# Second norm: the modulation of each token tile split between VectorE and ScalarE, from four banks

**Trace summary.** The page is one execution under the profiler, slowest core; times in us unless marked ns, Lnnn a source line. Parts: engine busy times, 40 slices in busy tenths (PEclk is TensorE's granted clock), DMA queues, the critical chain, the costliest instruction groups (busy, mean ns, idle before and its releaser), DMA issues.

```text
span 894.2 us, 14775 instructions
## 1 busy us (share of the span) xinstructions
PE 868.4 (97%) x5801; PEld 790.8 (88%) x5801; DVE 612.5 (68%) x976; ACT 494.7 (55%) x780; POOL 174.6 (20%) x189
## 2 busy tenths in 40 slices
PE   3899999999999999999999999999999999999998
PEld 3788899988688889999998888899999899999886
DVE  5875678877877687666665546597668666666552
ACT  3543768555657656544444546677765654444431
POOL 1016345565054520000000004271000000000000
PEclk9999999999999999999999999999999999999999
DMA  9966646456572665666666556553345566666650
GB/s 354 361 203 220 212 147 208 142 162 192 165 240 90 191 198 155 202 200 198 197 192 194 166 155 200 145 162 118 99 139 171 181 195 188 186 188 183 207 176 24
DMA packets 45844, 163.38 MB, mean 183 GB/s; under 512 B 5200, under 2 KB 5584, under 8 KB 45776
## 3 DMA queue, kind: packets, MB, share of 16 engines
q1 hardware_dynamic: 45776, 162.44, 57.4%
HBM read 161.37 MB, written 1.05 MB: 182 GB/s over the span
## 4 chain that ended last, share of the span: by engine, by line
PE 88%; DVE 5%; ACT 3%; DMA 2%; issue 1%; SPq 0%; POOL 0%; DVEq 0%; ACTq 0%
PE bank L518 36%; PE bank L506 34%; PE bank L533 3%; PE bank L703 2%; PE bank L865 2%; PE bank L680 2%; DVE w_lo L1673 1%; DMA x<-in_x 1%; PE bank L705 1%; PE bank L656 1%; DMA w_raw<-in_weights 1%; PE bank L613 1%; PE bank L684 1%; PE bank L759 1%; PE bank L707 1%
## 5 line engine op out<-in xcount | busy, mean ns | idle before, releaser
L1105 ACT ACTIVATE w_hi<-w_raw 128x1024 fp32r<-128x1024 f32 (+2 forms) x249 | 259.5, 1049 | 226.5 <-PE bank L518 121.1
L1673 DVE TENSOR_TENSOR w_lo<-w_raw,w_hi 128x1024 fp32r<-128x1024 f32 (+2 forms) x249 | 301.4, 1221 | 77.5 <-ACT w_hi L1105 76.9
L518 PE MATMUL bank<-h_hi,w_hi 128*128 128x256 f32 x904 | 254.6, 282 | 0.0
L518 PE MATMUL bank<-h_lo,w_hi 128*128 128x256 f32 x904 | 251.8, 279 | 0.0
L518 PE MATMUL bank<-h_hi,w_lo 128*128 128x256 f32 x904 | 251.8, 279 | 0.0
L518 PEld LDWEIGHTS bank<-h_lo,w_hi 128*128 128x128 f32 x904 | 171.4, 190 | 0.5 <-issue 0.2
L518 PEld LDWEIGHTS bank<-h_hi,w_hi 128*128 128x128 f32 x904 | 169.9, 188 | 1.0 <-issue 0.5
L518 PEld LDWEIGHTS bank<-h_hi,w_lo 128*128 128x128 f32 x904 | 169.8, 188 | 0.0
L506 PE MATMUL bank<-w_hi,h_hi 128*128 128x512 f32 (+1 forms) x240 | 96.5, 402 | 2.6 <-DVE w_lo L1673 1.9
L2548 POOL TENSOR_TENSOR ada_acc<-ada_acc,w_raw 128x512 f32<-128x512 f32 x56 | 82.2, 1468 | 68.3 <-ACT w_raw L1109 63.2
L506 PE MATMUL bank<-w_lo,h_hi 128*128 128x512 f32 (+1 forms) x240 | 94.0, 392 | 0.0
(11 more groups left out here) (321 smaller groups left out, 1404.5 us busy)
## 6 DMA issues: line engine op xcount, KB each, us to landing
w_raw<-in_weights SPq DMA_DIRECT2D x298, 512.0 KB, 4.3
w_raw<-in_weights SPq DMA_DIRECT2D x4, 360.0 KB, 3.6
x<-in_x SPq DMA_DIRECT2D x1, 1024.0 KB, 9.7
gate_row<-in_gate_bias SPq DMA_DIRECT2D x2, 512.0 KB, 6.9
out<-x SPq DMA_DIRECT2D x4, 256.0 KB, 3.4
w_raw<-in_weights SPq DMA_DIRECT2D x3, 256.0 KB, 2.6
const<-in_constants SPq DMA_DIRECT2D x1, 285.5 KB, 7.1
cols<-in_columns SPq DMA_DIRECT2D x1, 208.5 KB, 2.6
```

The lines of the kernel that those rows point to most:

```text
L518: mm = e.matmul(o, ws[p], xs[q], start=(k + kk == 0 and i == 0 and b % 2 == 0), stop=(k + kk == kts - 1 and i == 2 and (b % 2 == 1 or b == ...
L1105: e.activation(w_hi[i % NSPLIT][:, 0:c], raw[v % NRAW][:, 0:c], ACT.Copy).then_inc(*rounded(v))
L1673: e.tensor_tensor(w_lo[i % NSPLIT][:, 0:c], raw[v % NRAW][:, 0:c], w_hi[i % NSPLIT][:, 0:c].bitcast(F32), ALU.subtract).then_inc(*rested(v))
```

**Starting point.**

| what | value |
|---|---|
| time, median of 3 runs | 892.94 us (892.92 to 893.14) |
| profiled execution | 895.99 us, its span 894.2 us |
| TensorE (PE) busy | 868.4 us, 97% |
| VectorE (DVE) busy | 612.5 us, 68% |
| ScalarE (ACT) busy | 494.7 us, 55% |
| GpSimd (POOL) busy | 174.6 us, 20% |
| 231 to 241 us, of 10 us: PE, DVE, ACT busy | 8.18, 9.18, 7.24 us |
| one modulation on VectorE, 128x128 from PSUM (L2200) | 0.403 us, x16 |
| one rounding of h, 128x256 (L1109) | 0.419 us, x8 |
| one rest of h, 128x256 (L2207) | 0.422 us, x8 |
| modulation on ScalarE in the first norm, 128x256 (L1144) | 0.580 us, x8 |
| gating, adding a half, 128x512 (L2178, L2184) | 0.688, 0.688 us |
| square of a half and its sum (L1116), at 235.90 | 0.61 + 0.19 us |
| a weight unit: rounding (L1105), rest (L1673), mean | 1.049, 1.221 us |
| scaling of a tile, two halves (scr, L1109), at 238.39 | 1.34 us |
| GpSimd's power for tile 1 (L2572), at 237.80 | 0.56 us |

**Task.**

```python
x = x + gate[:, None, :] * y                     # end of layer 0, y = (o * silu(z)) @ w_out
shift, scale, gate = jnp.split(cond @ ada_w[1] + ada_b[1], 3, axis=-1)
h = rms_norm(x, norm_g[1]) * (1 + scale[:, None, :]) + shift[:, None, :]
q, k, v, z = split_cols(h @ w_in, [Q_W, KV_W, KV_W, Q_W])     # layer 1 (moba)
```

**Modification.** ScalarE gets a modulation of its own (an Identity activation with scale and bias) and takes pairs 1 and 3 of each tile; VectorE keeps pairs 0 and 2. Each pair has a PSUM bank to itself: 6, 7, 0, 1 for tile 0 and 4, 5, 6, 7 for tile 1. A modulation waits for the transposes of its own pair only. The lists of ScalarE and VectorE in this stage are put in another order; TensorE's list keeps its order, with other waits for banks.

```diff
         def turned_tile(t, kp):
-            return banks[((6, 7), (4, 5))[t][kp // 2]], kp % 2 * S
+            return banks[((6, 7, 0, 1), (4, 5, 6, 7))[t][kp]]
...
 TensorE: tile_turns
-                    w.wait_ge(*free[kp // 2])
+                    w.wait_ge(*free[kp])
...
 ScalarE
+            def tile_modulate(t, kp):
+                bank = turned_tile(t, kp)
+                w.wait_ge(*ada_cols.at(6 + kp // 2))
+                w.wait_ge(*ada_done.at((1, kp // 2)))
+                w.wait_ge(*x_turned.at((1, t, kp)))
+                if kp > 1:
+                    w.wait_ge(*h_rested.at((1, 2 * kp - 3, t)))
+                for kk in range(2):
+                    k, o = 2 * kp + kk, kp % 2 * S + kk * P
+                    mod = e.activation(tmp[t][:, o:o + P], bank[:, kk * P:(kk + 1) * P], ACT.Identity,
+                                       bias=ada[:, 1, k:k + 1], scale=ada[:, 1, KT + k:KT + k + 1])
+                mod.then_inc(*act_modulated((1, t, kp)))
...
             tile_scales(0)
+            tile_modulate(0, 1)
             tile_round(0, 0)
+            tile_round(0, 1)
             square_half(1, 1, 0, x_added.at(("nsa", 0, 1)))
             rounds(q0[2], 0)
-            tile_round(0, 1)
+            tile_modulate(0, 3)
+            tile_round(0, 2)
+            tile_round(0, 3)
             square_half(1, 1, 1, x_added.at(("nsa", 1, 1)))
             rounds(q0[3], 0)
-            tile_round(0, 2)
             tile_scales(1)
-            tile_round(0, 3)
-            tile_round(1, 0)
-            tile_round(1, 1)
-            tile_round(1, 2)
-            tile_round(1, 3)
+            for kp in (1, 3):
+                tile_modulate(1, kp)
+                tile_round(1, kp - 1)
+                tile_round(1, kp)
 VectorE: tile_modulate
-                w.wait_ge(*x_turned.at((1, t, kp | 1)))
+                w.wait_ge(*x_turned.at((1, t, kp)))
...
             half_added(1, 0)
-            half_gated(0, 1)
             tile_mean(0)
-            half_added(0, 1)
             rests(q0[1], 0)
             tile_modulate(0, 0)
+            half_gated(0, 1)
+            tile_rest(0, 0)
+            tile_rest(0, 1)
+            half_added(0, 1)
+            rests(q0[2], 0)
+            tile_modulate(0, 2)
             half_gated(1, 1)
-            tile_rest(0, 0)
+            tile_rest(0, 2)
             half_added(1, 1)
-            tile_modulate(0, 1)
-            tile_modulate(0, 2)
-            tile_rest(0, 1)
-            rests(q0[2], 0)
+            tile_rest(0, 3)
             tile_mean(1)
-            tile_rest(0, 2)
-            tile_modulate(0, 3)
             rests(q0[3], 0)
-            tile_rest(0, 3)
-            tile_modulate(1, 0)
-            tile_modulate(1, 1)
-            tile_rest(1, 0)
-            tile_rest(1, 1)
-            tile_modulate(1, 2)
-            tile_modulate(1, 3)
-            tile_rest(1, 2)
-            tile_rest(1, 3)
+            for kp in (0, 2):
+                tile_modulate(1, kp)
+                tile_rest(1, kp)
+                tile_rest(1, kp + 1)
```

More of the change, by code:

```diff
@@ L336, in program @@
         x_scaled, keys_copied = signal("x_scaled"), signal("keys_copied")
-        squared, norm_mean, norm_power, diag_done, x_turned, modulated, spread, h_rounded, h_rested = (
-            signal(n) for n in ("squared", "norm_mean", "norm_power", "diag_done", "x_turned", "modulated",
+        squared, norm_mean, norm_power, diag_done, x_turned, modulated, act_modulated, spread, h_rounded, h_rested = (
+            signal(n) for n in ("squared", "norm_mean", "norm_power", "diag_done", "x_turned", "modulated", "act_modulated",
                                 "h_spread", "h_rounded", "h_rested"))
@@ L895, in tile_turns @@
                     w.wait_ge(*x_scaled.at((1, kp // 2, t)))
-                    w.wait_ge(*free[kp // 2])
-                    turn(turned_tile(t, kp)[0], [(turned_tile(t, kp)[1] + kk * P,
-                                                  scr[:, t, (2 * kp + kk) * P:(2 * kp + kk + 1) * P])
-                                                 for kk in range(2)]).then_inc(*x_turned((1, t, kp)))
+                    w.wait_ge(*free[kp])
+                    turn(turned_tile(t, kp), [(kk * P, scr[:, t, (2 * kp + kk) * P:(2 * kp + kk + 1) * P])
+                                              for kk in range(2)]).then_inc(*x_turned((1, t, kp)))
             for t in range(TT):
@@ L911, in residual @@
                             plain_turns(i, (0, 1), s, turned)
-            tile_turns(0, [ada_cols.at(9), o_evicted.at(("nsa", 7))])
+            tile_turns(0, [ada_cols.at(9), o_evicted.at(("nsa", 7)), o_gated.at(("nsa", 3)), o_evicted.at(("nsa", 7))])
             h_tile = lambda k, t: [h_rounded.at((1, k, t)), h_rested.at((1, k, t))]
@@ L918, in tensor @@
                     if t == 0 and j == 3:
-                        tile_turns(1, [y_gated.at(("nsa", 1, 0)), y_gated.at(("nsa", 1, 1))])
+                        tile_turns(1, [y_gated.at(("nsa", 1, 0)), y_gated.at(("nsa", 1, 1)), modulated.at((1, 0, 0)),
+                                       act_modulated.at((1, 0, 1))])
                     tile_products("moba_q0", j, t, 1, (h_hi, h_lo), h_tile, y_gated.at(("nsa", 0, 1)))
-            whole(linear("moba_q1", 0, (h_hi, h_lo), h_of(1), True, [o_gated.at(("nsa", 3)), ada_cols.at(9)]))
+            whole(linear("moba_q1", 0, (h_hi, h_lo), h_of(1), True, [modulated.at((1, 0, 2)), act_modulated.at((1, 0, 3))]))
             whole(linear("moba_kv", 1, (h_hi, h_lo), h_of(1), True, [hn_scaled.at(("moba_q0", 1, 0))]))
@@ L924, in tensor @@
                 if j == 1:
-                    q_turns("moba_q0", 0, banks[5], modulated.at((1, 1, 3)))
-                    q_turns("moba_q0", 1, banks[6], modulated.at((1, 1, 3)))
+                    q_turns("moba_q0", 0, banks[5], act_modulated.at((1, 1, 3)))
+                    q_turns("moba_q0", 1, banks[6], act_modulated.at((1, 1, 3)))
                 if j == 2:
-                    q_turns("moba_q1", 0, banks[4], modulated.at((1, 1, 3)))
+                    q_turns("moba_q1", 0, banks[4], act_modulated.at((1, 1, 3)))
                     q_turns("moba_q1", 1, banks[5], heads_placed.at(("moba_q0", 0)))
-            k_turns("moba_kv", 0, banks[7], modulated.at((1, 1, 3)))
+            k_turns("moba_kv", 0, banks[7], act_modulated.at((1, 1, 3)))
             first = {0: heads_placed.at(("moba_q0", 1)), 1: heads_placed.at(("moba_kv", 0)),
@@ L1450, in tile_round @@
                 k, here = 2 * kp, slice(t * P, (t + 1) * P)
-                w.wait_ge(*modulated.at((1, t, kp)))
+                w.wait_ge(*(act_modulated if kp % 2 else modulated).at((1, t, kp)))
                 copy(h_hi[:, k:k + 2, here], tmp[t][:, kp % 2 * S:(kp % 2 + 1) * S].rearrange(
                     "p (k t) -> p k t", k=2)).then_inc(*h_rounded((1, k, t), (1, k + 1, t)))
+            def tile_modulate(t, kp):
[10 more added lines that the diff above has]
+                mod.then_inc(*act_modulated((1, t, kp)))
             q0, free_squares = of["moba_q0"], hn_summed.at(("nsa_q1", 1))
@@ L2192, in tile_modulate @@
             def tile_modulate(t, kp):
-                bank, at = turned_tile(t, kp)
+                bank = turned_tile(t, kp)
                 w.wait_ge(*ada_done.at((1, kp // 2)))
-                w.wait_ge(*x_turned.at((1, t, kp | 1)))
+                w.wait_ge(*x_turned.at((1, t, kp)))
                 if kp > 1:
@@ L2199, in tile_modulate @@
                     k, o = 2 * kp + kk, kp % 2 * S + kk * P
-                    mod = e.tensor_scalar(tmp[t][:, o:o + P], bank[:, at + kk * P:at + (kk + 1) * P],
+                    mod = e.tensor_scalar(tmp[t][:, o:o + P], bank[:, kk * P:(kk + 1) * P],
                                           ada[:, 1, KT + k:KT + k + 1], ada[:, 1, k:k + 1], ALU.mult, ALU.add)
```

**Predicted.** TensorE, busy 97% of the span, was taken as the bound. Last group 3.8 us later, less some 0.2 us of short waits: net about +3.6 us on 892.94, so 896.5 us, 894.2 to 898.4 in 8 of 10 cases.

**Outcome.** Run time stayed within half a per cent, up by 0.49%.

The changed kernel takes 897.61 us (median of 5 runs, 896.47 to 898.80) against 892.94 us before (5 runs, 892.38 to 894.92). The ratio is 1.0049, with a 95% interval from 1.0032 to 1.0066: slower, by about 4.4 us (the ratio is that of the means; the medians lie 4.7 us apart).

What follows compares the result with a forecast made beforehand.

Steps and rivals of the forecast that it cites:

- The chain through VectorE's halves: Second norm: reordered gating and adding delay squares, weight roundings and tile 1's scaling; tile 0's last product group starts 3.8 us later.
- The size inside the stage: Second norm: last product group of tile 0 near 244.1 instead of 240.26 us, 3.8 us later; net about +3.6 us.
- tile 1's short waits: TensorE's short waits in tile 1 of the second norm go away, giving back some 0.2 us.
- the start of the chain: VectorE in the second norm: first modulation at 232.3 us, gating ends at 233.6, two rests, addition ends at about 235.2.
- What the change wins: Token tile 0: first modulation about 0.3 us earlier, no 0.54 us gap between first two products; at most about 1.6 us.
- The whole passes to the end: After 250 us TensorE waits visibly only 1.0 + 0.8 us, so the second norm's added delay reaches the end almost whole.
- The way to the other side: Second norm: shorter ScalarE chain, additions in time, 1.6 us of TensorE waits vanish, giving 891.4 us; no separate chance given.

**Why the prediction was right.**

Forecast were 896.5 us and a slower kernel; measured were 897.61 us, 0.49% slower by the means. The main cause of the loss is the order in which the change puts the work of VectorE and ScalarE, not the split and not the banks: with the split and the four banks kept and the old order restored, the stage from the last nsa_out product to the first moba_q1 product takes 15.68 us (before 16.05, after 19.13) and the kernel 892.94 us, the time of before. With the new order alone and all modulations on VectorE the stage takes 20.24 us.

- The chain through VectorE's halves: right. The forecast was that gating and adding of half (0, 1), the first half of tile 1, which used to run while VectorE waited anyway, would hold up ScalarE's square, the third weight unit behind it, VectorE's modulation (0, 2), the second half (1, 1), its square, and with it tile 1's transposes. The square of half (1, 1) ran 4.64 us behind the last nsa_out product before and 8.70 after. TensorE's last product group of tile 0 moved from 9.00 to 12.16 us behind the last nsa_out product, and it stood 3.45 to 3.46 us behind that square in every kernel with the new order on ScalarE. With gating and adding of half (0, 1) put back alone the stage was 0.87 us shorter, with both halves put back 1.79 us. The rest came back with the old order of ScalarE's squares, roundings and second modulation and of VectorE's modulation (0, 2), fourth weight unit and rests, which were moved together.
- Why a ready instruction waits: with both halves put back, half (1, 1) was added by 234.99 us, yet ScalarE idled 1.24 us and squared it only at 238.36, after two roundings that stood ahead of it and were not ready. The Trainium skill, "PSUM — Partial Sum Buffer", section "Engine vs sequencer instructions", says that the queues of ScalarE, VectorE and GpSimd are strict FIFO; this trace agrees, with that idle 1.24 us. So what stands behind a wait in a list shares the wait.
- The size inside the stage: forecast 3.8 us for the last group of tile 0, measured 12.16 - 9.00 = 3.16; forecast 3.6 us for the stage, measured 3.08 (tile 1's short waits, put at 0.2 us, gave back 0.1). The mis-sized term is the start of the chain. The first modulation was put at 232.3 us and the addition's end at 235.2. With 1.55 us added to the changed kernel's times, so that the last nsa_out product stands at 231.26 us as before, they came at 230.50 + 1.55 = 232.05 and 233.23 + 1.55 = 234.78. GpSimd's power, a link ahead of the first scaling, took 0.56 us instead of 0.94, with no addition of VectorE beside it, and TensorE's first transposes came 0.24 instead of 0.61 us behind the last product. The forecast had no such term. The 0.4 us at the addition's end had grown to 0.7 at the last group of tile 0 (243.42 against 244.1), in small steps.
- What the change wins: right. Before, TensorE waited 0.54 us between the first two product groups of tile 0; after, 12 products run without such a wait from 232.08 us. With the split kept and the old order restored TensorE has no such wait there either, and the stage is 0.37 us shorter than before: too little for the timed ratio, whose interval is 1.8 us wide.
- The whole passes to the end: right, what follows the stage took 646.9 and 647.0 us, and TensorE's visible waits there are 1.0 + 0.8 us in both.
- The total: 4.4 us against 3.1 in the stage. That it lies above the 3.6 us of the forecast, though the stage came out below, is no merit of the forecast: the rest lies ahead of the stage, where the diff changes nothing that TensorE does and whose length scatters by about 3 us among executions of the kernel before. No run shows that it belongs to the change.
- The way to the other side, in which the additions still end in time and TensorE's 1.6 us of waits vanish (891.4 us), did not come: counted from the last nsa_out product the additions ended 4.1 and 5.0 us later than before, and no order that ran gained more than 0.37 us.

**What to carry to other kernels.**

When several engines hand small pieces to each other in program order, the order of their lists can cost more than the load: here moving pairs of 0.8 us to another engine took 0.4 to 1.1 us off the stage, and the order that came with it added over 3 (15.68 us in the old order, 19.13 in the new). Ahead of such a change, follow the piece that the next stage waits for (here the square of the last half) through both lists and add up what stands ahead of it; work that fills a wait is free only where it is. Judge such a change by the stage's length in the trace, as executions of one kernel scatter here by about 3 us (892.14 to 895.10 us for the kernel before).

**What the runs showed of the hardware.**

GpSimd's power on a 128x1 column took 0.94 us for tile 0 in the four profiles where VectorE's addition x<-x,tmp had started 0.16 to 0.17 us before it and ran beside it (the kernel before, the two with one or both halves of tile 1 put back, the one with the split in the old order), and 0.56 us in the two with the addition moved away and VectorE idle. In the kernel before and in the changed one:

```profile
229.96 0.68 DVE L2184 TENSOR_TENSOR x<-x,tmp 128x512 f32<-128x512 f32 x1
...
230.12 0.94 POOL L2572 TENSOR_TENSOR stats<-stats 128x1 f32<-128x1 f32 x1 [12.29 <-DVE stats L2189]
```

```profile
228.33 0.16 DVE L2204 SCALAR_TENSOR_TENSOR stats<-stats 128x1 f32<-128x1 f32 x1 [0.86 <-ACT squares L1116]
...
228.58 0.56 POOL L2581 TENSOR_TENSOR stats<-stats 128x1 f32<-128x1 f32 x1 [12.30 <-DVE stats L2204]
```

With a shorter overlap it took 0.68 us: tile 1's power from 236.86, beside a rest of h from 236.70 to 237.11, in the kernel with the split in the old order. In the kernel before, where such a rest started 0.09 us after tile 1's power, the power took 0.56 us and the rest 0.43. The Trainium skill, "SBUF — State Buffer", section "Who interferes with whom", says that a VectorE instruction with two SBUF inputs contends with a GpSimd instruction that reads SBUF, that the lock on the ports they share is exclusive, and that issue order decides who blocks. The power that starts second agrees in direction, but it is 0.38 us longer while the addition ran for 0.52 us beside it. The rest that starts second shows no block: 0.43 us, where the eight rests of that kernel have a median of 0.42. That the addition is the cause of the longer power was not tried by itself.

ScalarE's modulation of 128x128 from PSUM takes 0.450 us (median of 8), VectorE's 0.406; two in a row 0.81 and 0.73. For pieces of this size the two engines are nearly equal.
